# Attention of a hybrid encoder: heads' values as two 64-column halves, one bank of denominators, smaller fillers, corners on VectorE

**Profiler page.** How to read it: one execution, slowest core, us unless ns; L and a number is a source line. 1 busy time by engine, 2 the same in 40 slices (tenths; PEclk the granted TensorE clock), 3 DMA queues, 4 the chain that set the end, 5 groups by cost and what they waited for, 6 DMA issues and landing times.

```text
span 2928.5 us, 30379 instructions; the slowest of 8 cores (2916.6 to 2928.5 us)
## 1 busy us (share of the span) xinstructions
PE 2625.7 (90%) x11776; PEld 1110.4 (38%) x11776; DVE 1282.8 (44%) x1923; ACT 817.1 (28%) x1179; POOL 350.4 (12%) x439
## 2 busy tenths in 40 slices
PE   4999999777777799999998999999777768999999
PEld 1444443333333233444443444444233323444443
DVE  3234434545545444423445244334578734324444
ACT  3110012355565533011104100111467722110010
POOL 0000000121121100000000000000046520000000
PEclk9999999789899899999998999999889979999999
DMA  5522220210000104222212321221011032222213
GB/s 138 79 33 33 33 40 1 40 29 15 15 15 4 29 8 72 37 36 37 37 22 34 53 32 26 44 44 22 4 18 27 2 51 44 37 36 36 37 29 115
DMA packets 56096, 105.84 MB, mean 36 GB/s; under 512 B 4624, under 2 KB 5776, under 8 KB 55952
## 3 DMA queue, kind: packets, MB, share of 16 engines
q0 software_dynamic: 44288, 83.90, 18.4%
q1 hardware_dynamic: 11664, 19.99, 2.3%
HBM read 179.37 MB, written 8.39 MB: 64 GB/s over the span
## 4 chain that ended last, share of the span: by engine, by line
PE 82%; ACT 8%; DVE 5%; issue 2%; DMA 2%; SPq 1%; POOL 1%; ACTq 0%; POOLq 0%; DVEq 0%
PE ps L288 82%; ACT arena L297 6%; DVE arena L300 3%; DVE arena L304 2%; ACT L297 1%; SPq L326 1%; DMA arena<-xT 0%; DMA arena<-lru_wout 0%; DMA arena<-attn_wout 0%; POOL arena L304 0%; DMA arena<-attn_win 0%; ACT ps L297 0%; DVE arena L571 0%; DVE arena L603 0%; DVE arena L308 0%
## 5 line engine op out<-in xcount | busy, mean ns | idle before, releaser
L288 PE MATMUL ps<-arena 128*128 128x512 bf16 (+4 forms) x11776 | 2625.7, 382 | 299.3 <-ACT arena L297 141.7
L288 PEld LDWEIGHTS ps<-arena 128*128 128x128 bf16 (+2 forms) x11776 | 1110.4, 100 | 1814.1 <-issue 266.3
L297 ACT ACTIVATE arena<-ps 128x512 bf16<-128x512 f32 (+6 forms) x712 | 465.5, 658 | 1802.9 <-PE ps L288 1775.5
L304 DVE TENSOR_TENSOR arena<-arena,ps 128x512 bf16<-128x512 bf16 x352 | 242.1, 688 | 955.3 <-PE ps L288 955.3
L300 DVE SCALAR_TENSOR_TENSOR arena<-ps,arena 128x512 f32<-128x512 f32 (+3 forms) x688 | 503.6, 733 | 220.4 <-PE ps L288 218.6
L297 ACT ACTIVATE arena<-arena 128x512 bf16<-128x512 f32 (+4 forms) x338 | 249.6, 756 | 227.9 <-PE ps L288 127.1
L304 POOL TENSOR_TENSOR arena<-arena 128x512 bf16<-128x512 f32 (+2 forms) x112 | 181.5, 1622 | 326.5 <-PE ps L288 139.3
L300 DVE SCALAR_TENSOR_TENSOR arena<-arena,ps 128x512 bf16<-128x512 f32 (+1 forms) x224 | 167.6, 811 | 78.8 <-ACT ps L297 52.6
L439 POOL DMA_DIRECT2D arena<-ffn_win x88 | 62.4, 712 | 1152.3 <-PE ps L288 1151.1
L304 DVE TENSOR_TENSOR arena<-ps,arena 64x512 bf16<-64x512 f32 (+1 forms) x128 | 88.2, 690 | 131.7 <-PE ps L288 94.4
L445 POOL DMA_DIRECT2D arena<-ffn_wout x88 | 47.2, 549 | 510.6 <-PE ps L288 509.6
(11 more groups left out here) (20 smaller groups left out, 62.9 us busy)
## 6 DMA issues: line engine op xcount, KB each, us to landing
arena<-ffn_win POOLq DMA_DIRECT2D x88, 512.0 KB, 5.4
arena<-ffn_wout POOLq DMA_DIRECT2D x88, 256.0 KB, 7.2
arena<-xT SPq DMA_DIRECT2D x32, 256.0 KB, 10.8
outT<-arena SPq DMA_DIRECT2D x32, 256.0 KB, 3.0
arena<-attn_win POOLq DMA_DIRECT2D x8, 768.0 KB, 9.5
arena<-lru_win POOLq DMA_DIRECT2D x8, 512.0 KB, 5.4
arena<-bias_tab SPq DMA_DIRECT2D x8, 256.0 KB, 4.9
arena<-attn_wout POOLq DMA_DIRECT2D x8, 256.0 KB, 6.3
```

What stands on the lines that cost most here:

```text
L288: self.P.op("pe", lambda e: e.matmul(out_ap, lhsT, rhs, start=start, stop=stop), reads=reads, writes=[self.ps_t[bank]])
L297: self.P.op("act", lambda e: e.activation(out=out, in_=in_, func=func, **kw), reads=reads, writes=writes)
L304: self.P.op(eng, lambda e: e.tensor_tensor(out=out, in0=in0, in1=in1, op=op), reads=reads, writes=writes)
```

**Starting point.**

| | us |
|---|---|
| median of 3 runs | 2932.68 |
| profiled execution, its own time | 2930.0 |
| its span (slowest core) | 2928.5 |
| TensorE busy (matmul) | 2625.7 (90%) |
| VectorE busy | 1282.8 (44%) |
| ScalarE busy | 817.1 (28%) |
| GpSimd busy | 350.4 (12%) |
| chain that ended last: TensorE | 82% of the span |

**Reference program.**

```python
q, k, v = jnp.split(h @ w_in, 3, axis=-1)
q = rms_norm(q.reshape(b, nc, CHUNK, N_HEADS, HEAD_DIM), q_gain)   # CHUNK 64
k = rms_norm(k.reshape(b, nc, CHUNK, N_HEADS, HEAD_DIM), k_gain)
k_band = chunk_band(k); v_band = chunk_band(v)                     # 8 chunks back and its own
scores = jnp.einsum('bnqhd,bnkhd->bnhqk', q, k_band) * (HEAD_DIM ** -0.5)
scores = jnp.where(valid, scores + bias, MASK_VALUE)               # bias by clipped distance
probs = jax.nn.softmax(scores, axis=-1)
out = jnp.einsum('bnhqk,bnkhd->bnqhd', probs, v_band).reshape(b, s, d)
return out @ w_out
```

**Modification.** The values and the ones are now separate weights. A step's `stage2` is four matmuls with 64 weight columns each: the two heads' values write the lower and the upper 64 partitions of bank 4, and the same two E with a block of ones write the two halves of bank 5. At the end of a tile, one logarithm reads bank 5 and a copy on VectorE takes bank 4 into SBUF; exponential and multiplication then work from SBUF. The values of two pairs are computed over the two pairs before, half in each, in four slots instead of three. `P1` and the output chunks are split into halves of four matmuls, and the fillers are given out by weights per step: its columns, plus 1.5 where the step's `stage2` opens a new tile. The clearing of a corner of E goes from GpSimd to VectorE. Two of the three E buffers and the slots of the output weights lie elsewhere, and six of the eight output weights are loaded one pair earlier.

```diff
@@ stage1
-                P.op("pool", lambda e: e.memset(E[r][0:64, :, 576 - lo:640 - lo], 0.0), reads=Ex_t[r], writes=et)
+                P.op("dve", lambda e: e.memset(E[r][0:64, :, 576 - lo:640 - lo], 0.0), reads=Ex_t[r], writes=et)
@@ stage2
-            v = i % 3
+            v = i % NV
             for hh in range(2):
-                self.mm(4 + hh, self.psum[4 + hh][:, osl], Vall[:, v, kt, hh * 64:hh * 64 + 128], E[r][:, hh, 0:nq],
+                hs = slice(hh * 64, (hh + 1) * 64)
+                self.mm(4, self.psum[4][hs, osl], Vall[:, v, kt, hs], E[r][:, hh, 0:nq],
                         first, last, [v_t[v][kt], E_t[r]] + vw_t[v] + Ex_t[r])
+            for hh in range(2):
+                hs = slice(hh * 64, (hh + 1) * 64)
+                self.mm(5, self.psum[5][hs, osl], self.ones[:, hs], E[r][:, hh, 0:nq],
+                        first, last, [E_t[r], self.const_t] + Ex_t[r])
             if last:
                 tsl = slice(t * TT, (t + 1) * TT)
-                self.act(rsn[0:64, :], self.psum[4][64:128, :], AF.Ln, [self.ps_t[4]], [rsn_t])
-                self.act(rsn[64:128, :], self.psum[5][0:64, :], AF.Ln, [self.ps_t[5]], [rsn_t])
+                self.act(rsn, self.psum[5], AF.Ln, [self.ps_t[5]], [rsn_t])
+                P.op("dve", lambda e: e.tensor_copy(out=Osb, in_=self.psum[4]), reads=[self.ps_t[4]], writes=[Osb_t])
                 self.act(rsn, rsn, AF.Exp, [rsn_t], [rsn_t], scale=-1.0)
-                for hh in range(2):
-                    hs = slice(hh * 64, (hh + 1) * 64)
-                    self.tt(attnT[hs, i, tsl], self.psum[4 + hh][hs, :], rsn[hs, :], ALU.mult,
-                            [self.ps_t[4 + hh], rsn_t], [at_t[i][t]])
+                self.tt(attnT[:, i, tsl], Osb, rsn, ALU.mult, [Osb_t, rsn_t], [at_t[i][t]])
@@ proj_chunks
-                out.append((1.73, lambda t=t: P1(p, t, 0, 6)))
-                out.append((1.73, lambda t=t: P1(p, t, 1, 7)))
-                if p % 2 == 0:
-                    out.append((0.87, lambda t=t: V(p, 4 * t, 6)))
...
+            if i % 2 == 0 and i + 3 < 8:
+                vp, vk = i + 2, list(range(0, 8))
+            elif i % 2 == 1 and i + 2 < 8:
+                vp, vk = i + 1, list(range(8, 16))
+            nv = [0, 2, 3, 3]
...
+                for which in range(2):
+                    for half in range(2):
+                        out.append((0.87, lambda t=t, which=which, half=half: P1(p, t, which, 6 + which, half)))
...
@@ main loop
+        for k in range(LA, ns):
+            if seq[k - LA][2] and k > LA:
+                wgt[k] += 1.5
...
-                goal = total * (g % ns + 1 - LA) / (ns - LA)
+                goal = total * (cum[k] - cum[LA - 1]) / (cum[ns - 1] - cum[LA - 1]) if k >= LA else 0.0
...
-            elif pend:
-                pend.pop(0)()
+            else:
+                for _ in range(2):
+                    if pend:
+                        pend.pop(0)()
```

More of the change, by code:

```diff
@@ L524, in attention @@
         rsn_t = T()
-        E = [self.alloc([128, 2, TT], BF16) for _ in range(2)]
-        E.append(self.WBflat[:, 9 * 1024:10 * 1024].rearrange("p (h q) -> p h q", h=2))
+        Osb = self.alloc([128, TT], F32)
+        Osb_t = T()
+        E = [self.WBflat[:, j * 1024:(j + 1) * 1024].rearrange("p (h q) -> p h q", h=2) for j in (8, 9)]
+        E.append(self.alloc([128, 2, TT], BF16))
         E_t = [T() for _ in range(3)]
-        Ex_t = [[], [], [self.WB_t[9]]]
+        Ex_t = [[self.WB_t[8]], [self.WB_t[9]], []]
         NE = 3
-        Vall = self.WBflat[:, 0:9 * 1024].rearrange("p (v k c) -> p v k c", v=3, k=16)
-        v_t = [[T() for _ in range(16)] for _ in range(3)]
-        vw_t = [self.WB_t[3 * v:3 * v + 3] for v in range(3)]
+        NV = 4
+        Vall = self.WBflat[:, 0:8 * 1024].rearrange("p (v k c) -> p v k c", v=NV, k=16)
+        v_t = [[T() for _ in range(16)] for _ in range(NV)]
+        vw_t = [self.WB_t[2 * v:2 * v + 2] for v in range(NV)]
         WAall = self.WAflat.rearrange("p (s m) -> p s m", s=3)
-        for v in range(3):
-            P.op("pool", lambda e, v=v: e.memset(Vall[:, v, :, 64:128], 1.0), writes=v_t[v],
-                 extra=self.phase_lasts if v == 0 else ())
         def load_pair(i):
@@ L561, in attention, with P1 @@
         rs2v = rs2.rearrange("p (w q) -> p w q", w=2)
-        def P1(p, t, which, bank):
+        def P1(p, t, which, bank, half=None):
             s = p % 3
@@ L567, in P1 @@
             tsl = slice(t * TT, (t + 1) * TT)
-            for kc in range(NCH):
+            for kc in (range(NCH) if half is None else range(4 * half, 4 * half + 4)):
                 self.mm(bank, self.psum[bank], w[:, kc, which * 128:(which + 1) * 128], self.hT[:, kc, tsl],
                         kc == 0, kc == NCH - 1, [self.WA_t[s], self.h_t[kc][t]])
+            if half == 0:
+                return
             P.op("dve", lambda e: e.tensor_copy(out=raw[r][:, which, :], in_=self.psum[bank]),
@@ L599, in V, with proj_chunks @@
                         [self.WA_t[sa], self.WA_t[sb], self.h_t[kc][t]])
[L600 to L603, removed]
+            va, vb = p % NV, (p + 1) % NV
+            order = (va, vb) if lo == sa else (vb, va)
+            for j, sl in enumerate(order):
+                P.op("dve", lambda e, j=j, sl=sl: e.tensor_copy(out=Vall[:, sl, kt, :], in_=self.psum[bank][:, j * 128:(j + 1) * 128]),
                      reads=[self.ps_t[bank]], writes=[v_t[sl][kt]])
-        def proj_chunks(p):
+        def proj_chunks(i):
+            p = i + 1
             out = []
-            for t in range(NT):
-                out.append((1.73, lambda t=t: P1(p, t, 0, 6)))
-                out.append((1.73, lambda t=t: P1(p, t, 1, 7)))
-                if p % 2 == 0:
-                    out.append((0.87, lambda t=t: V(p, 4 * t, 6)))
[L613 to L617, removed]
+            vp, vk = None, []
+            if i % 2 == 0 and i + 3 < 8:
[3 more added lines that the diff above has]
+            nv = [0, 2, 3, 3]
+            j = 0
+            for t in range(NT):
+                for which in range(2):
+                    for half in range(2):
+                        out.append((0.87, lambda t=t, which=which, half=half: P1(p, t, which, 6 + which, half)))
+                mine = vk[j:j + nv[t]]
+                j += nv[t]
+                for kt in mine[0:2]:
+                    out.append((0.87, lambda kt=kt: V(vp, kt, 6 + kt % 2)))
+                out.append((0.6, lambda t=t: P2(p, t, 6)))
+                for kt in mine[2:]:
+                    out.append((0.87, lambda kt=kt: V(vp, kt, 7)))
             if p + 3 < 8:
@@ L630, in attention @@
         load_pair(3)
-        out_w = []
-        out_wt = []
+        out_w = [None] * 8
+        out_wt = [None] * 8
         def load_out_w(i):
             if i < 6:
-                sl = 6 + i if i < 3 else i - 3
-                dst = self.WBall[:, sl, :]
-                wt, sem = self.WB_t[sl], self.WB_sem[sl]
+                dst = self.WBall[:, i, :]
+                wt, sem = self.WB_t[i], self.WB_sem[i]
             else:
@@ L644, in load_out_w, with out_chunk @@
                   sem, writes=[wt])
-            out_w.append(dst)
-            out_wt.append(wt)
-        def out_chunk(t, c, bank):
+            out_w[i] = dst
+            out_wt[i] = wt
+        def out_chunk(t, c, bank, half=None):
             tsl = slice(t * TT, (t + 1) * TT)
-            for i in range(8):
+            for i in (range(8) if half is None else range(4 * half, 4 * half + 4)):
                 self.mm(bank, self.psum[bank], out_w[i][:, c * 128:(c + 1) * 128], attnT[:, i, tsl], i == 0, i == 7,
                         [out_wt[i], at_t[i][t]])
+            if half == 0:
+                return
             self.tt(self.xT[:, c, tsl], self.psum[bank], self.xT[:, c, tsl], ALU.add,
@@ L693, in stage2 @@
             osl = slice(a - TT * t, bnd - TT * t)
-            v = i % 3
+            v = i % NV
             for hh in range(2):
-                self.mm(4 + hh, self.psum[4 + hh][:, osl], Vall[:, v, kt, hh * 64:hh * 64 + 128], E[r][:, hh, 0:nq],
+                hs = slice(hh * 64, (hh + 1) * 64)
+                self.mm(4, self.psum[4][hs, osl], Vall[:, v, kt, hs], E[r][:, hh, 0:nq],
                         first, last, [v_t[v][kt], E_t[r]] + vw_t[v] + Ex_t[r])
+            for hh in range(2):
+                hs = slice(hh * 64, (hh + 1) * 64)
+                self.mm(5, self.psum[5][hs, osl], self.ones[:, hs], E[r][:, hh, 0:nq],
+                        first, last, [E_t[r], self.const_t] + Ex_t[r])
             if last:
                 tsl = slice(t * TT, (t + 1) * TT)
-                self.act(rsn[0:64, :], self.psum[4][64:128, :], AF.Ln, [self.ps_t[4]], [rsn_t])
-                self.act(rsn[64:128, :], self.psum[5][0:64, :], AF.Ln, [self.ps_t[5]], [rsn_t])
+                self.act(rsn, self.psum[5], AF.Ln, [self.ps_t[5]], [rsn_t])
```

(31 more changed lines are left out.)

**Outcome.** Change in run time: -1.6%.

| | before | after |
|---|---|---|
| median | 2932.7 us | 2883.3 us |
| ratio, after to before | | 0.9835 (95% interval 0.9816 to 0.9855) |
| profiled execution, own time / span | 2930.0 / 2928.5 us | 2881.1 / 2879.6 us |
| spans of the eight cores | 2916.6 to 2928.5 us | 2866.5 to 2879.6 us |
| TensorE busy, matmuls (page of the slowest core: 5 before, 0 after) | 2625.7 us, 11776 | 2631.3 us, 12224 |

The kernel became 49 us faster. The 448 added matmuls cost TensorE almost nothing; its idle time fell by 55 us. A program that runs on all cores is at times slowed on one die; such executions are left out of all ratios, medians and ranges here, so that one experiment (all values in every second pair) stands on a single execution, without an interval (in three others the cores of its undisturbed die took 2910 to 2926 us).

The account below looks back on a forecast made before the run. Attention was taken as bounded by TensorE's program order (379 us busy, 106 idle of 485). Waits 38, values 7, clock 8 and corners at most 2 sum to 55 us off 2932.7, so 2878 us, range 2845 to 2928.

Parts of the forecast that it names:

- main term: Attention's tile changes: freeing banks 4 and 5 early takes 38 us off 49.8 us of TensorE waits for VectorE's tensor-tensor operations.
- The read-out: Tile end in attention: one copy frees bank 4, one logarithm bank 5, the rest works from SBUF; 38 us less waiting.
- 8 us of clock: TensorE in attention: less idle time lifts the granted clock a little, 2% of 379 us busy time.
- The 3.12 us wait: Tile change: next tile's first value matmul waits for the old tile's first multiplication to read its bank; becomes about 1 us.
- ScalarE's exponentials: Attention: TensorE's 35.2 us of waits for them were expected to stay.
- The forecast's main risk: stage2: 64-column halves run one after another, costing 66 us and giving 2944 us; slower by over 0.2% had chance 0.14.
- The values spread: Attention's head pairs: splitting the values over both pairs takes 7 of 12.3 us of TensorE's waits for their casts.
- the corners: Attention: moving the clearing of E's corner from GpSimd to VectorE is worth 2 us at most.
- the added weight puts fillers into it.: Tile changes: the wait cut from 3.1 to about 1 us gets filled with other matmuls; part of the 38 us gain.

**Why the prediction was right in its main term, and what its sum left out.**

The change made the kernel 49 us faster (2932.7 to 2883.3 us; 55 were forecast). The main cause is the new read-out: with the value matmuls in column halves, the denominators in one bank, and the old tile's banks freed by one copy and one logarithm, and all else as before except the start (and the slots for values and the places of two buffers and of the output weights), attention ended 49.8 us earlier than in the old kernel with only its start mended (1037.3 against 1087.1 us), and the kernel took 2875.8 us. "Six pairs" below are the first six of the eight head pairs, "the rest" what follows in attention.

- **The read-out.** Forecast: 38 us of waits at tile changes and 8 us of clock, together 46. Measured: 47.9 us in the pairs and the rest of attention (35.5 and 12.4), of which 1.7 may be the earlier output weights, for which TensorE waited that long on the mean of the cores. The mechanism was read rightly. Against the old kernel, TensorE's idle time from the first pair to the end of attention fell by 38 us (107.6 to 69.6, means of the cores) and its busy time by 6 us (394.4 to 388.2) though there were more matmuls; in six pairs of one core the granted clock rose from 0.90 to 0.95, and the read-out's multiplications, which had kept TensorE waiting for 29.9 us, no longer did, with 9.3 us for the copy instead. From the start of the first logarithm the old kernel freed its two banks after 2.59 and 3.32 us; the new one frees them after about 1.2 and 0.60. What is not shown is how much of this the copy does: with the copy left out of the whole change the banks came free after 1.98 and 0.60 us and the kernel took 2889.9 us, its interval overlapping that of the change, but there weighted fillers stood at the tile changes.
- **The rows it was read from.** The 3.12 us wait that the forecast lets fall to 1 us is the longest and came twice in six pairs of that core; their 24 tile changes cost 1.25 us each on average. Of the 49.8 us of waits for tensor-tensor operations, 43.3 were the read-out's and 6.4 those of the multiplication by the bias. Of the 35.2 us put down to ScalarE's exponentials, 12.8 were for the scores; 14.8 were for the projection's logarithms and 7.6 already for the next sublayer's normalisation. That they stay was right (27.8 us in six pairs of one core, 26.1 with the new read-out).
- **The column halves.** The forecast's main risk was that two 64-column matmuls run one after the other, for 66 us. They ran side by side: the second of a pair started 3 or 4 ns after the first, where full-width matmuls of 512 columns mostly start 215 to 227 ns apart, and 168 of them of 408 ns each made TensorE busy for 27.5 us.
- **The values spread, and the corners.** Forecast: 7 and 2 us. On top of the new read-out, the two together took 12.7 us off the six pairs. Without it, spreading the values gained nothing: the old kernel with its start mended took 2923.3 us with the values spread and 2922.9 without, because the idle time moved to the waits for the read-out's multiplications (29.9 to 51.3 us on one core). The wait for the casts was real, but behind it stood the bank.
- **The start was not in the sum.** The old kernel filled its blocks of ones on GpSimd, those fills waited for the stage before, and the loads of the attention weights stood behind them in GpSimd's order; TensorE then waited 13.0 us on one core, and 10.2 to 13.0 on all. With the loads alone put first, the first pair started 9.9 us earlier, attention ended 6.3 us earlier and the kernel took 2922.9 us. The excerpt of the diff leaves the removed fills out; what stood behind them in the queue had to be read from the code below them.
- **The step that failed: "the added weight puts fillers into it."** The prediction counted the weighted, halved fillers as help. They do cover the wait for the copy (18.3 us without them, 2.5 with), but the change with the old even fillers took 2862.6 us, and its attention ended 17.2 us earlier. Attention with them is 8.9 us longer in six pairs and 8.5 in the rest. About half of that is idle time (8.9 us on the mean of the cores) and half is busy time of the same matmuls at a lower granted clock (8.8 us; in the rest 0.92 against 0.96). In six pairs of one core the waits moved: to the squares on GpSimd (1.3 to 8.5 us), to the projection's copies, whose bank the next value chunk needs (none to 7.5), and to ScalarE (18.4 to 26.7). With uneven values the same fillers were far dearer: 2922.1 us against 2875.8 (where the corners too were on GpSimd), the clock at 0.88 against 0.95. Why they bring those waits is argued only: fillers given out in a bunch at one step put a projection chunk and the matmul that needs its squares back to back, and hold up the next step's scores. Whether halving or weighting does it was not tried.

So the forecast of 2878 was close partly by luck. To the end of attention, which came 50.6 us earlier, it left out the start (6 us) and had 6 us too little for the read-out, the values and the corners (61.5 where 55 were forecast), and against these stands the cost of the fillers (17 us), which it had as a help.

**What to carry to other kernels.**

Where the next tile's first matmul waits until a whole chain has read its PSUM bank, shorten what holds the bank: here the denominators of both heads went into one bank that a single logarithm reads, a copy took the other bank out, and the chain went on from SBUF, 47.9 us in all (the copy's own share is open). Order the fillers only after that, and measure them apart, since work moved to cover one wait can open others (17 us here). Look for what stands behind a removed instruction in its engine's order, the issue of loads above all: its release can be worth more than the instruction. A part that gains nothing alone (spreading the values) can gain once the wait behind it is gone. And an undo of one part in the full change can look like the main cause when it only fails together with another part: all values in every second pair cost 39 us beside the weighted fillers, but with even fillers the same uneven values kept the read-out's gain.

**What the runs showed of the hardware.**

The granted clock set how long a pair took. In the changed kernel, these are three head pairs of core 5, with the same matmuls (PE is TensorE, PEclk its granted clock):

```profile
core 5: us, PE busy (x) PEld busy (x) DVE busy (x) ACT busy (x) POOL busy (x), PEclk, DMA share, GB/s
688.90:740.40 51.50, 43.56 (x304) 18.30 (x304) 29.17 (x72) 32.46 (x47) 9.01 (x9) 1.00 0.19 36
740.40:793.60 53.20, 45.12 (x304) 18.49 (x304) 29.51 (x72) 32.49 (x47) 9.06 (x9) 0.97 0.03 7
793.60:845.20 51.60, 43.56 (x304) 18.30 (x304) 29.23 (x73) 32.56 (x47) 8.26 (x8) 1.00 0.10 20
```

And two of core 0, in the same columns:

```profile
691.70:746.20 54.50, 46.63 (x304) 18.81 (x304) 28.98 (x72) 32.48 (x47) 9.02 (x9) 0.94 0.22 35
746.20:800.90 54.70, 46.69 (x304) 18.80 (x304) 29.10 (x73) 32.56 (x47) 9.08 (x9) 0.94 0.03 7
```

At a granted clock of 1.00 a pair takes 51.5 us, with parts of it at the lower of the two levels (1.2 GHz; mean 0.94) 54.6; the whole difference is in TensorE's busy time (43.6 against 46.6). Cores 0 and 7 were at a mean of 0.93 and 0.94 through the first six pairs, the other six at 0.97 or 0.98, and core 0 was the slowest of the execution (2879.6 us): the metric was set by the clock that one core happened to be granted. With the copy of the read-out left out of the changed kernel, all eight cores were at 0.93 or 0.94, and TensorE's busy time in the six pairs of core 5 was 277.8 us instead of 269.0: most of the 11.4 us that these pairs lost (327.6 against 316.2) is this difference too.
